# Down projection by seven block products: who forms the weight sums and low parts, VectorE or GpSimd

### Which function is being tuned?

```python
def conv_glu_ffn(h, w_up, conv_w, conv_b, w_down):
    a = h @ w_up
    S = a.shape[1]
    a1 = jnp.pad(a, ((0, 0), (1, 0), (0, 0)))[:, :S]
    a2 = jnp.pad(a, ((0, 0), (2, 0), (0, 0)))[:, :S]
    c = conv_w[0] * a2 + conv_w[1] * a1 + conv_w[2] * a + conv_b
    gate, val = jnp.split(c, 2, axis=-1)
    return (jax.nn.silu(gate) * val) @ w_down
...
def first_block(...):
    ...
        x = x + conv_glu_ffn(rmsnorm(x, ffn_norm_g[l]), ffn_w_up[l], ffn_conv_w[l],
                             ffn_conv_b[l], ffn_w_down[l])
    return rmsnorm(x, final_norm_g)
```

### What does the change do?

GpSimd keeps the weight sums and low parts of the first three units (`N_AHEAD`) and the differences of the last group. All other weight sums (8 in group 0, 22 in group 1, 11 in group 2) and the low parts of part 0 go to VectorE, in the program order shown at the end of the diff. The arithmetic is the same, and so are ScalarE's and TensorE's parts.

```diff
@@ -128,6 +128,8 @@
 
 SLABS = (((0, 1), (1, 1)), ((0, 0), (1, 1), (0, 1)), ((0, 0), (1, 0)), ((1, 0), (1, 1)))
 N_RAW, N_LATE = 6, 4
+
+N_AHEAD = 3
 
 
 def slab_at(half, i):
@@ -1135,22 +1137,17 @@
 
                 nc.gpsimd.tensor_tensor(raw_view(n, *into), raw_view(n, *left), raw_view(n, *right), op).then_inc(w_summed.sem, 1)
 
-            for n in range(N_UNITS):
-                g = n // UNITS
-                for half_row in SLABS[g]:
-                    raw_wait(n, *half_row)
-                if g == 0:
-                    down_sum(n, (0, 1), (1, 1), (0, 1), ALU.add)
-                elif g == 1:
-                    down_sum(n, (0, 0), (1, 1), (1, 1), ALU.add)
-                    down_sum(n, (0, 1), (0, 0), (0, 1), ALU.subtract)
-                elif g == 2:
-                    down_sum(n, (1, 0), (0, 0), (1, 0), ALU.add)
-                else:
-                    down_sum(n, (1, 0), (1, 1), (1, 0), ALU.subtract)
-                    continue
+            for n in range(N_AHEAD):
+                raw_wait(n, 0, 1)
+                raw_wait(n, 1, 1)
+                down_sum(n, (0, 1), (1, 1), (0, 1), ALU.add)
                 pool.wait_ge(*w_rounded(2 * n + 1))
                 nc.gpsimd.tensor_tensor(dw_low(n, 0), dw_value(n, 0), dw_hi(n, 0).bitcast(F32), ALU.subtract).then_inc(w_a_ready.sem, 1)
+            pool.wait_ge(*w_summed(w_sums(N_TWO - 1, 0)))
+            for n in range(N_TWO, N_UNITS):
+                raw_wait(n, 1, 0)
+                raw_wait(n, 1, 1)
+                down_sum(n, (1, 0), (1, 1), (1, 0), ALU.subtract)
 
             pool.wait_ge(unit_mm, N_TWO)
             split_slot(T_GDN, 0, T_GDN // 2 + 1)
@@ -3368,11 +3365,30 @@
                 dve.wait_ge(*t_high_in(t_place(n, part)))
                 V.tensor_tensor(dt_low(n, part), dt_value(n, part), dt_hi(n, part).bitcast(F32), ALU.subtract).then_inc(t_ready.sem, 1)
 
-            def down_w_low(n):
-
-                part = 1 if n < N_TWO else 0
-                dve.wait_ge(*w_rounded(2 * n + 2 if n < N_TWO else N_TWO + n + 1))
-                V.tensor_tensor(dw_low(n, part), dw_value(n, part), dw_hi(n, part).bitcast(F32), ALU.subtract).then_inc(w_b_ready.sem, 1)
+            def down_w_sum(n):
+
+                g = n // UNITS
+                if n == N_AHEAD:
+                    dve.wait_ge(*w_summed(w_sums(N_AHEAD - 1, 0)))
+                for half, row in SLABS[g]:
+                    j = raw_for(n, half, row)
+                    dve.wait_ge(*raw_in[raw_of(j)](16 * raw_turn(j)))
+                if g == 0:
+                    sums = (((0, 1), (1, 1), (0, 1), ALU.add),)
+                elif g == 1:
+                    sums = (((0, 0), (1, 1), (1, 1), ALU.add), ((0, 1), (0, 0), (0, 1), ALU.subtract))
+                else:
+                    sums = (((1, 0), (0, 0), (1, 0), ALU.add),)
+                for left, right, into, op in sums:
+                    V.tensor_tensor(raw_view(n, *into), raw_view(n, *left), raw_view(n, *right), op).then_inc(w_summed.sem, 1)
+
+            def down_w_low(n, part):
+
+                dve.wait_ge(*w_rounded(2 * n + part + 1 if n < N_TWO else N_TWO + n + 1))
+                if n == N_AHEAD and part == 0:
+                    dve.wait_ge(*w_a_ready(N_AHEAD))
+                ready = w_a_ready if part == 0 and n < N_TWO else w_b_ready
+                V.tensor_tensor(dw_low(n, part), dw_value(n, part), dw_hi(n, part).bitcast(F32), ALU.subtract).then_inc(ready.sem, 1)
 
             def down_late_sum(u):
 
@@ -3405,16 +3421,16 @@
                 up_gate_late(p)
                 up_value(p)
                 if p == PAIRS - 1:
-                    down_w_low(0)
+                    down_w_low(0, 1)
                     down_t_low(1, 0)
                     down_t_sum(0, 1)
-                    down_w_low(1)
+                    down_w_low(1, 1)
                     down_t_low(0, 1)
                 tap(p, 0, 1)
                 tap(p, 0, 0)
                 if p == PAIRS - 1:
                     down_t_sum(1, 1)
-                    down_w_low(2)
+                    down_w_low(2, 1)
                     down_t_low(2, 0)
                 tap(p, 1, 1)
                 if p == PAIRS - 1:
@@ -3434,7 +3450,8 @@
                 V.scalar_tensor_tensor(hlo[:, k, :], xres[:, k, :], both_g[:, k:k + 1], hhi[:, k, :].bitcast(F32), ALU.mult,
                                        ALU.subtract).then_inc(h_lo_done, 1)
 
-            for n in range(3, N_TWO):
+            down_w_sum(N_AHEAD)
+            for n in range(N_AHEAD, N_TWO):
                 g, u = divmod(n, UNITS)
                 if u:
                     down_t_sum(n, 0)
@@ -3442,10 +3459,13 @@
                 if u == 0:
                     down_t_sum(n, 0)
                     down_t_low(n - 1, 1)
+                down_w_low(n, 0)
                 down_t_low(n, 0)
+                down_w_low(n, 1)
                 if u:
                     down_t_low(n - 1, 1)
-                down_w_low(n)
+                if n + 1 < N_TWO:
+                    down_w_sum(n + 1)
                 if g == GROUPS - 2 and u >= 2:
                     down_late_sum(u - 2)
                 if g == GROUPS - 2 and u >= 3:
@@ -3458,19 +3478,19 @@
             down_t_low(N_TWO - 1, 1)
             for u in range(UNITS - 2, UNITS):
                 down_late_sum(u)
-            down_w_low(N_TWO)
+            down_w_low(N_TWO, 0)
             for u in range(UNITS - 3, UNITS):
                 down_late_low(u)
             for q in range(4):
                 bank_add(last, 0, q)
                 if q % 2:
-                    down_w_low(N_TWO + 1 + q // 2)
+                    down_w_low(N_TWO + 1 + q // 2, 0)
             for q in range(4):
                 bank_add(last, 1, q)
                 if q % 2:
-                    down_w_low(N_TWO + 3 + q // 2)
+                    down_w_low(N_TWO + 3 + q // 2, 0)
             for u in range(5, UNITS):
-                down_w_low(N_TWO + u)
+                down_w_low(N_TWO + u, 0)
                 if u < 5 + KT // 2:
                     lo_gained(u - 5)
             for q in range(4):
```

### What did one profiled run look like?

One profiled execution on the slowest core, in us unless ns is written; L12 is line 12 of the kernel. 1 busy time (PEld: TensorE's weight loads), 2 busy tenths in 40 slices (PEclk: granted clock), 3 DMA queues, 4 the chain that ended last, 5 costly groups with the idle time before them and its releaser, 6 DMA issues.

```text
span 2777.4 us, 35061 instructions
## 1 busy us (share of the span) xinstructions
PE 2682.0 (97%) x13530; PEld 2178.7 (78%) x13530; DVE 1602.0 (58%) x2214; ACT 1114.0 (40%) x1728; POOL 1161.5 (42%) x669
## 2 busy tenths in 40 slices
PE   8999999999999999888899999999998999999998
PEld 6888787777788888666778888888886888888886
DVE  7344652137566666798856666666626544445565
ACT  5322222324444444333444544444524433433442
POOL 4333443225777776464412222222335333333335
PEclk9999999999999999999999999999998999999999
DMA  4012231002222223722412222222222111111114
GB/s 151 31 46 76 101 105 46 31 31 106 70 86 81 84 76 121 289 106 106 152 55 79 64 67 68 64 72 64 64 100 91 39 39 39 39 39 38 39 54 162
DMA packets 116031, 220.03 MB, mean 79 GB/s; under 512 B 32048, under 2 KB 61904, under 8 KB 115744
## 3 DMA queue, kind: packets, MB, share of 16 engines
q1 hardware_dynamic: 109232, 195.78, 21.1%
q10 hardware_dynamic: 6192, 20.18, 2.0%
q0 software_dynamic: 448, 1.88, 0.2%
HBM read 183.14 MB, written 34.67 MB: 78 GB/s over the span
## 4 chain that ended last, share of the span: by engine, by line
PE 82%; DVE 9%; issue 3%; ACT 3%; DMA 2%; POOL 1%; SPq 0%; ACTq 0%; DVEq 0%; POOLq 0%
PE gemm L1213 20%; PE gemm L1214 19%; PE gemm L1215 19%; PE small L1953 2%; PE small L1395 2%; PE small L1941 1%; DVE h_lo_f L3364 1%; PE small L1796 1%; PE gemm L1336 1%; PE gemm L1339 1%; PE gemm L1340 1%; PE small L1508 1%; PE small L1528 1%; PE small L1213 1%; DVE xres L3401 1%
## 5 line engine op out<-in xcount | busy, mean ns | idle before, releaser
L1213 PE MATMUL gemm<-h_hi,w_hi 128*128 128x512 f32 x2120 | 888.8, 419 | 21.8 <-DVE h_lo L2991 8.9
L1214 PE MATMUL gemm<-h_lo,w_hi 128*128 128x512 f32 x2164 | 857.0, 396 | 0.0
L1215 PE MATMUL gemm<-h_hi,w_lo 128*128 128x512 f32 x1944 | 770.3, 396 | 0.0
L996 POOL TENSOR_TENSOR w_hi<-w_raw,unit_col 128x1024 fp32r<-128x1024 f32 x112 | 220.0, 1965 | 983.9 <-PE gemm L1215 885.4
L1213 PEld LDWEIGHTS gemm<-h_hi,w_hi 128*128 128x128 f32 x2120 | 401.4, 189 | 104.0 <-issue 9.9
L1214 PEld LDWEIGHTS gemm<-h_lo,w_hi 128*128 128x128 f32 x2164 | 410.0, 189 | 76.4 <-issue 2.9
L1215 PEld LDWEIGHTS gemm<-h_hi,w_lo 128*128 128x128 f32 x1944 | 366.5, 189 | 88.9
L1005 POOL TENSOR_TENSOR w_lo<-w_raw,w_hi 128x1024 fp32r<-128x1024 f32 x96 | 250.0, 2604 | 12.1 <-DVE w_lo L3150 4.9
L1174 POOL TENSOR_TENSOR w_hi<-w_raw,unit_col 128x1024 fp32r<-128x1024 f32 x32 | 60.6, 1895 | 311.2 <-PE gemm L1215 311.2
L3898 DVE SCALAR_TENSOR_TENSOR xres<-small,rstd_cols,xres 128x128 f32<-128x128 f32 x64 | 22.4, 350 | 155.8 <-PE small L1215 155.4
L2810 ACT ACTIVATE xres<-xres,stat 128x128 f32<-128x128 f32 (+3 forms) x64 | 49.7, 777 | 150.9 <-DVE stat L3904 150.6
(11 more groups left out here) (671 smaller groups left out, 5786.9 us busy)
## 6 DMA issues: line engine op xcount, KB each, us to landing
w_raw<-w_stream SPq DMA_DIRECT2D x170, 512.0 KB, 3.5
act_spill<-taps SPq DMA_DIRECT2D x22, 512.0 KB, 2.9
x_spill<-xres ACTq DMA_DIRECT2D x16, 512.0 KB, 2.9
norm<-w_stream SPq DMA_DIRECT2D x12, 512.0 KB, 5.3
h_hi_f<-w_stream SPq DMA_DIRECT2D x12, 512.0 KB, 5.2
v_gate<-w_stream SPq DMA_DIRECT2D x11, 512.0 KB, 4.3
v_val<-w_stream SPq DMA_DIRECT2D x11, 512.0 KB, 3.5
xres<-x_t SPq DMA_DIRECT2D x8, 512.0 KB, 8.0
```

Source lines behind the costliest of these rows:

```text
L996: nc.gpsimd.tensor_tensor(whi[d][:, :, :], raw[s][:, :, :], unit, ALU.mult).then_inc(w_hi_done, 1)
L1213: mm(dst, w_hi, a_hi, start=first, stop=False, skip_group_check=onto)
L1214: mm(dst, w_hi, a_lo, start=False, stop=False, skip_group_check=onto)
L1215: return mm(dst, w_lo, a_hi, start=False, stop=last, skip_group_check=onto)
```

### How long did it take before?

| | before |
|---|---|
| time, median of 3 runs | 2781.89 us (2779.89 to 2784.4) |
| the profiled execution, its own time | 2779.16 us |
| its span in the trace | 2777.4 us |
| mean granted TensorE clock | 0.989 |
| TensorE busy | 2682.0 us (97%) |
| VectorE busy | 1602.0 us (58%) |
| GpSimd busy | 1161.5 us (42%) |
| ScalarE busy | 1114.0 us (40%) |

### What happened to the run time?

The edit saved 1.1% of the run time.

| | before | after |
|---|---|---|
| time, median of 4 runs | 2780.89 us | 2752.51 us |
| the profiled execution, its own time | 2779.16 us | 2750.05 us |
| its span in the trace | 2777.4 us | 2748.2 us |
| mean granted TensorE clock | 0.989 | 0.990 |
| VectorE busy | 1602.0 us | 1579.1 us |

The ratio after to before is 0.9893, with a 95% interval of 0.9874 to 0.9913: the kernel is about 29 us faster. One execution of the kernel after, at 5156.58 us with a granted clock of 0.929, was disturbed and is left out of the ratio; the median counts it and would be 2751.82 us without it. VectorE got 71 operations more and is busy 23 us less.

A forecast was written before the change was run, and what follows sets the result against it. The prediction took VectorE, slowed by GpSimd, to bound the down projection's middle: 120 + 17 = 137 us in place of 152 gives 15, taken as 16 us, so 2766 us, range 2757 to 2777.

The forecast's parts named there:

- The mechanism: Down projection: VectorE's subtraction takes 1.78 us beside GpSimd's sum, 0.68 without; group 1's unit falls from 6.5 to 5.4 us.
- What bounded the stage: Middle of the down projection: VectorE sets the pace, busy 48.39 of 50 us; TensorE waits 30.0 us for its low parts.
- The sum: Groups 1 and 2: about 120 us for 22 units of VectorE operations plus 17 us, 137 against 152, gives 15 us.
- bank additions: Groups 1 and 2, on VectorE: 28 additions at an estimated 0.6 us each add 17 us.
- TensorE's floor: Groups 1 and 2: 24 matmuls a unit need at most 5.9 us, at most 130 us for 22 units.
- the overlap: Groups 1 and 2: successive VectorE operations overlap, which gives some time back; no size stated.
- the handovers to ScalarE: Groups 1 and 2: passing work to ScalarE costs some of the 15 us gain; no size stated.
- The stretch before the change: Groups 1 and 2 in the old kernel: about 152 us, from 1183 to 1335.
- group 0 would give nothing: Group 0 of the down projection: bound by DMA and TensorE, so no gain there.
- the gain would stop at some 22 us: Groups 1 and 2: TensorE's need of at most 22 x 5.9 = 130 us allows no larger gain.
- The way to the other side: The 30 moved units: VectorE waits for raw weights' DMA and ScalarE, 0.8 us lost each, 2790 us; slower overall got 0.05.

### Why the prediction had the cause right and the size wrong

**The mechanism holds.** The prediction said that GpSimd's sums and subtractions stretch VectorE's from 0.68 to 1.78 us, and that taking them away gains more than the additional operations cost. (What it called a subtraction of VectorE is an addition in group 1; the subtractions beside it are stretched as well, to 1.80 us.) That is the main cause of the measured outcome, a kernel 29 us faster (ratio 0.9893): with GpSimd's operations put back as spare work that nobody waits for, the changed kernel took 2794.2 us, more than before the change (2779.7 us in the same runs), and with GpSimd's operations in the old kernel narrowed to 4 of 128 columns, all handovers kept, it took 2747.8 us. It is GpSimd's reads that collide: with memsets as the spare work, 74.8 us of them, the time was 2748.8 us and VectorE's operations stayed at 0.68 us. The trace before shows the same from the other side: VectorE's additions to `xres`, with one operand in PSUM and one in SBUF, keep to 2.47 us for four while GpSimd's 1.73 us sum runs at the same time:
```profile
1197.47 1.73 POOL L1136 TENSOR_TENSOR tiny<-const,tiny 128x512 f32<-128x512 f32 x1
...
1197.98 2.47 DVE L3401 TENSOR_TENSOR xres<-xres,small 128x512 f32<-128x512 f32 x4
```
All this agrees with the Trainium skill, page "SBUF — State Buffer", section "Who interferes with whom": a VectorE instruction with two SBUF inputs contends with a GpSimd instruction that reads SBUF and not with one that only writes it. With at most one SBUF input, and outside its two-port modes, it does not contend, as the Trainium skill says there too, and the four additions in 2.47 us are such a case.

**What bounded the stage was named rightly, but the bounds behind it were sized too high.** The time predicted was 2766 us, a gain of 16, with a range from 2757 to 2777; 2752.5 us is 4.5 us below it, and the span in the trace fell by 29.2 us. The sum went wrong in three terms that together make the missing 13 us:

1. VectorE's operations were counted at their duration of 0.68 us, which made 137 us for groups 1 and 2, with 17 us of bank additions in it. They overlap: from start to start it is 0.60 us, which gives 106 us and, with the bank additions, 123 us. TensorE's floor was likewise taken from busy time, 5.9 us a unit or less and 130 us for 22 units; the starts of its matmuls lie 0.23 us apart, and a unit takes 5.55 us, 122 us for 22. The stretch from group 1's first product to group 3's took 130.5 us in place of the 137 that the sum had: 6.5 us. The prediction did name the overlap, but only as something that would balance the handovers to ScalarE. These cost next to nothing in the end: after the change VectorE's eight operations of a unit in group 1 follow each other without a gap, and in the old kernel with narrow GpSimd operations VectorE still waits 9.1 us for ScalarE in group 2, and the gain is there.
2. The stretch before the change was put at 152 us (1183 to 1335); from first product to first product it was 155.8 us (1190.71 to 1346.49): 3.8 us. Its slow half was group 2, where a unit took 7.03 us (1283.62 to 1304.71 for three), not the 6.52 us read in group 1: VectorE had two collisions a unit there and 1.05 us of waiting for ScalarE as well. These are its rows and GpSimd's in the kernel before:
```profile
1303.87 0.69 DVE L3369 TENSOR_TENSOR h_lo<-h_lo_f,h_lo 128x512 fp32r<-128x512 f32 x1 [0.70 <-ACT h_lo L2481]
1304.91 0.69 DVE L3369 TENSOR_TENSOR h_lo<-head,h_lo 128x512 fp32r<-128x512 f32 x1 [0.35 <-ACT h_lo L2481]
...
1306.13 1.78 DVE L3380 TENSOR_TENSOR yt<-yt 128x512 f32<-128x512 f32 x1
1307.83 1.78 DVE L3385 TENSOR_TENSOR yt_r<-yt,yt_r 128x512 fp32r<-128x512 f32 x1
```
```profile
1306.00 1.36 POOL L1153 TENSOR_TENSOR w_ex<-norm,w_ex 128x512 fp32r<-128x512 f32 x1 [3.98 <-ACT w_ex L2466]
1307.32 1.74 POOL L1136 TENSOR_TENSOR w_raw<-w_raw 128x512 f32<-128x512 f32 x1
```
17.2 of the 29 us came from group 2 and 8.1 from group 1. Some 1.5 us of the 17.2 are TensorE's clock: in the kernel before, behind a wait of 2.58 us, the granted clock was 0.51 from 1335.5 to 1338.8 us (its lower level, 1.2 GHz), and eight matmuls started 0.43 us apart in place of 0.23. Group 2 after the change has no such stretch.
3. That group 0 would give nothing, being bound by DMA and TensorE, was wrong. Unit 4 began 3.2 us earlier. The last taps of the layer in front share VectorE with the start of this stage; without GpSimd's sums of units 3 and later beside them they end sooner, so the DMA that waits for them was issued at 1131.85 in place of 1133.94 us, and behind it the sum took 0.70 us on VectorE in place of 1.27 on GpSimd. With the memsets as spare work unit 4 began at 1143.96 us (1143.90 after the change), with the subtractions at 1147.64 us (1147.08 before it): collisions here too.

**The forecast that the gain would stop at some 22 us because of TensorE** fell with the same misreading: it set 22 units at 5.9 us, by busy time, against 152 us. With 5.55 us and the true stretch the room was 34 us, of which 25 were gained. What is left above the floor are mainly the bank additions at the group boundaries, where TensorE still waits for VectorE.

**The way to the other side**, VectorE blocked in order by a DMA or by ScalarE, did not come: between 1187 and 1250 us VectorE waits six times for TensorE, 3.5 us in all and 0.7 us at most, and no wait of it for a raw weight's DMA stands among the costly ones.

**What each half was worth.** With only the low parts moved (41 of the 71 GpSimd operations left) the kernel took 2767.3 us, with only the sums moved (30 left) 2759.2 us. More operations left on GpSimd cost more, but not at a fixed price: 14.8 us for 41 is 0.36 us each, 6.7 us for 30 is 0.22 us each. Bursts of sums, a wait of 0.70 us for ScalarE next to a collision, and the lower clock behind a long wait each add to it. How much each of these adds where they occur together was not separated.

### What carries over to other kernels?

Before sharing elementwise work between VectorE and GpSimd, look in the timeline whether VectorE's operations with two SBUF operands last longer (here 1.78 us against 0.68) while GpSimd reads SBUF; then one engine doing all of it can be faster than two, and work with a PSUM operand or a pure write is what can run beside it. For the capacity of an engine count from start to start and not by duration or busy share: 0.60 against 0.68 us on VectorE and 0.23 against 0.40 us on TensorE are behind 6.5 of the 13 us that the forecast missed here; the others came from a stretch and a group that were not measured each by itself. Compare an engine's work a unit, waits and collisions included, with that of the engine behind it for every stage by itself; only what is above the other's pace is paid.

### What was not expected of the hardware?

With spare subtractions on GpSimd beside the changed kernel, one of 128x512, which takes 1.04 to 1.55 us elsewhere in that trace, is in it for 15.22 us, while VectorE ran its two-operand operations with no gap between them, each in 0.68 or 0.69 us; it came to its end after VectorE's first gap, of 0.27 us. From there on the two took turns, and VectorE's operations lasted 1.52 us. The length of a GpSimd row is rough, but a second case reads the same. With only the low parts moved, a sum that began at 1202.22 us ended at 1209.73, after VectorE's run of operations without a gap had ended at 1208.58:
```profile
1202.22 7.51 POOL L1138 TENSOR_TENSOR w_raw<-norm,w_raw 128x512 f32<-128x512 f32 x1 [11.63 <-DMA w_raw<-w_stream]
```
```profile
1207.90 0.68 DVE L3376 TENSOR_TENSOR h_lo<-h_lo_f,h_lo 128x512 fp32r<-128x512 f32 x1
1209.85 1.69 DVE L3371 TENSOR_TENSOR h_lo_f<-h_hi_f,yt 128x512 f32<-128x512 f32 x1 [1.27 <-PE gemm L1222]
```
So VectorE, as long as its two-operand operations came without a gap, kept GpSimd's out over many of them. The Trainium skill, page "SBUF — State Buffer", section "SBUF: two separate sides", says that whichever instruction starts first gets the shared pair of ports for the whole instruction and that "the other fully blocks". In these traces the block went on over more than one instruction, some 24 of VectorE's in the first case.
